# Every eighth token as a core's queries, with row products that leave out the queries that cannot see a tile

## The diff under test

Core c now takes the prompt tokens c, c+8, c+16, ... as its queries, and the host puts the outputs back in order. With that the position of a row of the other cores' tokens is nearly the same on all cores, and for each token tile there is a number of queries that see nothing of it on any core: SEEN_FROM = 0, 6, 24, 43, 61 for the five tiles. Products leave these queries out: the latent products of the scores (tiles 0 to 3) and of the latents run over 4 heads by 66, 60, 42, 23 and 5 queries instead of 4 by 66. The mask product comes first in a score tile, and it and the rotary product stay full. For the mixed token rows the weights are laid out by query and then head, so that the first queries are the first columns; a product begins at column 4 times Y_FROM = 0, 24, 72, 72, 72 and runs over 328, 304, 256, 256 and 256 columns. VectorE writes the weights in the new order by reading its bank across heads, and `results(h)` loads every fourth column of y as the stationary operand.

```diff
+SEEN_FROM = [max(0, -(-(t0 + 1 - KEPT - (CORES - 1)) // (CORES - 1))) for t0, _ in TILES]
...
+Y_FROM = [min(s, (RH * OWN + HK - 256) // RH) for s in SEEN_FROM]
...
-    krot, decay = p("key_rotary", [P, 2, T]), p("decay", [P, NT, RH, OWN])
+    krot, decay = p("key_rotary", [P, 2, T]), p("decay", [P, NT, OWN, RH])
...
-                mm(out, xh, a_hi[0:n, t, :], start=(t == 0), stop=False, skip_group_check=True)
-                mm(out, xl, a_hi[0:n, t, :], start=False, stop=False, skip_group_check=True)
-                last = mm(out, xh, a_lo[0:n, t, :], start=False, stop=(t == NT - 1), skip_group_check=True)
+                seen = slice(RH * Y_FROM[t], AN)
+                mm(out[:, seen], xh, a_hi[0:n, t, seen], start=(t == 0), stop=False, skip_group_check=True)
+                mm(out[:, seen], xl, a_hi[0:n, t, seen], start=False, stop=False, skip_group_check=True)
+                last = mm(out[:, seen], xh, a_lo[0:n, t, seen], start=False, stop=(t == NT - 1), skip_group_check=True)
...
-            rows = slice(h * OWN, (h + 1) * OWN)
+            rows = slice(h, RH * OWN, RH)
...
+            seen = slice(SEEN_FROM[t], OWN)
             for f in range(2):
                 wait(pe, s_scaled, 2 * t + f - 3)
                 to = pairs[t % 2][0:n, f, 0:HH * OWN]
+                mm(to.rearrange("p (h i) -> p h i", h=HH), ident_r[0:n, 0:n], mask_r[0:n, t, :].unsqueeze(1).to_broadcast([n, HH, OWN]), start=True, stop=False, skip_group_check=True)
                 for r in range(2):
-                    mm(to, c_t[:, r, t0:t0 + n], qa_t[:, r, HH * f:HH * f + HH, :].rearrange("p h i -> p (h i)"), start=(r == 0), stop=False)
-                mm(to.rearrange("p (h i) -> p h i", h=HH), ident_r[0:n, 0:n], mask_r[0:n, t, :].unsqueeze(1).to_broadcast([n, HH, OWN]), start=False, stop=False)
-                mm(to, kr_stack[:, t0:t0 + n], qr_stack[:, HH * f:HH * f + HH, :].rearrange("p h i -> p (h i)"), start=False, stop=True).then_inc(s_done, 1)
+                    mm(to.rearrange("p (h i) -> p h i", h=HH)[:, :, seen], c_t[:, r, t0:t0 + n], qa_t[:, r, HH * f:HH * f + HH, seen], start=False, stop=False, skip_group_check=True)
+                mm(to, kr_stack[:, t0:t0 + n], qr_stack[:, HH * f:HH * f + HH, :].rearrange("p h i -> p (h i)"), start=False, stop=True, skip_group_check=True).then_inc(s_done, 1)
...
-                    last = mm(bank(2 * f + r)[:, 0:HH * OWN], c_tok[0:n, t, r * P:(r + 1) * P], scores[0:n, t, f, :], start=(t == 0), stop=(t == NT - 1))
+                    seen = slice(SEEN_FROM[t], OWN)
+                    last = mm(heads_of(2 * f + r)[:, :, seen], c_tok[0:n, t, r * P:(r + 1) * P], scores[0:n, t, f, :].rearrange("p (h i) -> p h i", h=HH)[:, :, seen],
+                              start=(t == 0), stop=(t == NT - 1), skip_group_check=True)
...
-            V.scalar_tensor_tensor(a_tok[0:n, t, 0:RH * OWN], bank(t % 3)[0:n, 0:RH * OWN], r2_tok[0:n, t:t + 1],
-                                   decay[0:n, t].rearrange("p h i -> p (h i)"), ALU.mult, ALU.mult).then_inc(a_out, 1)
+            V.scalar_tensor_tensor(a_tok[0:n, t, 0:RH * OWN].rearrange("p (i h) -> p i h", h=RH), bank(t % 3)[0:n, 0:RH * OWN].rearrange("p (h i) -> p i h", h=RH), r2_tok[0:n, t:t + 1],
+                                   decay[0:n, t], ALU.mult, ALU.mult).then_inc(a_out, 1)
             if t == 0:
                 dve.wait_ge(a_out, 1)
-                V.tensor_copy(a_tok[:, 0, 0:RH * OWN].rearrange("p (h i) -> p h i", h=RH)[:, :, VROW], new_r[:]).then_inc(a_ready, 1)
+                V.tensor_copy(a_tok[:, 0, RH * VROW:RH * OWN], new_r[:]).then_inc(a_ready, 1)
...
-    own = N_META + ROWS * core + np.arange(ROWS)
+    own = N_META + core + CORES * np.arange(ROWS)
...
-    return out, krot.astype(f), _by_tile(decay.astype(f))
+    return out, krot.astype(f), _by_tile(np.ascontiguousarray(decay.swapaxes(1, 2)).astype(f))
```

More of the change, by code:

```diff
@@ L2086 @@
     latent = {k: np.stack([q["out_" + k] for q in r]) for k in ("ckv", "kr")}
-    whole = {k: np.concatenate([v[0, OWN:KEPT], v[:, 0:ROWS].reshape(SEQ, -1)]) for k, v in latent.items()}
+    whole = {k: np.concatenate([v[0, OWN:KEPT], v[:, 0:ROWS].swapaxes(0, 1).reshape(SEQ, -1)]) for k, v in latent.items()}
     states = np.stack([np.roll(q["out_st_s"], HK * (c % 2), axis=0).transpose(1, 0, 2)[(np.arange(RH) - c // 2) % RH] for c, q in enumerate(r)])
     final = np.stack([np.concatenate([r[2 * h]["out_st_p"], r[2 * h + 1]["out_st_p"]]) for h in range(RH)])
-    return (y[:, 0:ROWS].reshape(1, SEQ, D), y[:, NEW].reshape(NB, 1, D),
+    return (y[:, 0:ROWS].swapaxes(0, 1).reshape(1, SEQ, D), y[:, NEW].reshape(NB, 1, D),
             whole["ckv"][None, None], whole["kr"][None, None], final[None, None],
```

## The program it belongs to

```python
# retention, for a query i and the tokens j it sees (j <= i), per head
scores = einsum('bihd,bjhd->bhij', q, k) * decay      # decay is 0 for j > i
o      = einsum('bhij,bjhe->bihe', scores, v) + q S_prev * q_decay
# latent attention of the prompt, per head
s = einsum('bqhd,bkhd->bhqk', q, k) * scale
s = where(k_pos <= q_pos, s, -inf)
p = softmax(s); o = einsum('bhqk,bkhd->bqhd', p, v)
```

## Where the time went without the edit

| | |
|---|---|
| median of 3 runs | 366.3 us (366.16 to 366.45) |
| the profiled execution | 367.15 us, span of its slowest core 365.4 us |
| spans of the eight cores | 361.5 to 365.4 us |
| granted TensorE clock | 0.998 to 1.000 of full speed |
| busy TensorE, weight loads, VectorE, ScalarE, GpSimd | 94%, 72%, 73%, 38%, 11% of the span |
| moved by DMA | 84.59 MB, mean 232 GB/s |

### Profiler output for the unedited kernel

How to read it: one execution, slowest core, us unless ns; L and a number is a source line. 1 busy time by engine, 2 the same in 40 slices (tenths; PEclk the granted TensorE clock), 3 DMA queues, 4 the chain that set the end, 5 groups by cost and what they waited for, 6 DMA issues and landing times.

```text
span 365.4 us, 7578 instructions; the slowest of 8 cores (361.5 to 365.4 us)
## 1 busy us (share of the span) xinstructions
PE 345.1 (94%) x3068; PEld 261.7 (72%) x3068; DVE 267.1 (73%) x480; ACT 137.4 (38%) x313; POOL 39.0 (11%) x54
## 2 busy tenths in 40 slices
PE   0699999999999989999999999999999999999996
PEld 0599996458889868798788888566766655555553
DVE  2760699998886477699788898657212899999965
ACT  0858539575246679344334432030110111111100
POOL 0001319523005060000000000000000000000000
PEclk9999999999999999999999999999999999999999
DMA  7999738329007999789544429379677999999901
GB/s 156 341 336 353 272 116 241 119 69 315 37 2 231 310 296 333 232 289 333 189 154 138 145 74 314 139 235 309 228 268 226 351 332 337 346 341 342 351 32 29
DMA packets 15347, 84.59 MB, mean 232 GB/s; under 512 B 3118, under 2 KB 3792, under 8 KB 7120
## 3 DMA queue, kind: packets, MB, share of 16 engines
q1 hardware_dynamic: 14160, 79.39, 65.3%
q0 software_dynamic: 1152, 4.72, 3.9%
HBM read 83.15 MB, written 0.95 MB: 230 GB/s over the span
## 4 chain that ended last, share of the span: by engine, by line
PE 74%; DVE 15%; ACT 4%; issue 3%; DMA 2%; DVEq 0%; SPq 0%; ACTq 0%
PE pair L515 25%; PE pair L524 6%; PE pair L487 4%; PE pair L488 4%; PE pair L489 4%; PE pair L855 3%; DVE ring_lo L228 3%; PE pair L665 2%; PE pair L835 2%; DMA x_raw<-in_x_t 2%; DVE ret_keys_sin L1422 2%; PE pair L554 2%; PE pair L742 2%; PE pair L555 2%; PE pair L556 2%
## 5 line engine op out<-in xcount | busy, mean ns | idle before, releaser
L228 DVE TENSOR_TENSOR ring_lo<-ring_raw,ring_hi 128x2048 fp32r<-128x2048 f32 (+3 forms) x18 | 34.8, 1937 | 13.2 <-ACT ring_hi L223 13.2
L487 PE MATMUL pair<-wq_hi,page_t_hi 128*128 128x260 f32 x128 | 38.6, 301 | 0.3 <-issue 0.3
L488 PE MATMUL pair<-wq_hi,page_t_lo 128*128 128x260 f32 x128 | 36.2, 283 | 0.0
L489 PE MATMUL pair<-wq_lo,page_t_hi 128*128 128x260 f32 x128 | 36.2, 283 | 0.0
L1272 ACT ACTIVATE k_squares<-pair 128x512 f32<-128x512 f32 x32 | 19.2, 599 | 40.8 <-PE pair L489 39.1
L223 ACT ACTIVATE ring_hi<-ring_raw 128x2048 fp32r<-128x2048 f32 (+3 forms) x18 | 28.7, 1598 | 10.2 <-PE pair L574 5.3
L487 PEld LDWEIGHTS pair<-wq_hi,page_t_hi 128*128 128x128 f32 x128 | 24.1, 189 | 3.9 <-issue 2.1
L1620 DVE TENSOR_REDUCE page_ssq<-k_squares 128x8 f32<-128x512 f32 x32 | 21.7, 680 | 6.9 <-ACT k_squares L1272 6.9
L1558 DVE SCALAR_TENSOR_TENSOR fold<-ring_raw,padded,fold 128x512 f32<-128x512 f32 x30 | 22.5, 751 | 5.2 <-ACT padded L1336 3.8
L554 PE MATMUL pair<-ring_hi,x_hi 128*128 128x288 f32 (+1 forms) x40 | 12.9, 322 | 12.7 <-DVE ring_lo L228 12.7
L488 PEld LDWEIGHTS pair<-wq_hi,page_t_lo 128*128 128x128 f32 x128 | 24.1, 189 | 0.1
(11 more groups left out here) (393 smaller groups left out, 871.5 us busy)
## 6 DMA issues: line engine op xcount, KB each, us to landing
ring_raw<-in_w_up SPq DMA_DIRECT2D x6, 1024.0 KB, 10.4
ring_late<-in_w_down SPq DMA_DIRECT2D x5, 1024.0 KB, 17.7
ring_raw<-in_w_down SPq DMA_DIRECT2D x5, 1024.0 KB, 19.3
ring_raw<-in_w_rv SPq DMA_DIRECT2D x4, 1024.0 KB, 6.8
ring_raw<-in_w_rg SPq DMA_DIRECT2D x4, 1024.0 KB, 7.8
ring_raw<-in_w_gr SPq DMA_DIRECT2D x4, 1024.0 KB, 9.7
ring_late<-in_w_up SPq DMA_DIRECT2D x4, 1024.0 KB, 8.6
ring_mid<-in_w_gm SPq DMA_DIRECT2D x3, 1024.0 KB, 14.4
```

The costliest lines, as they stand in the source:

```text
L228: self.nc.vector.tensor_tensor(self.low_of(g)[:, cols], self.raw_of(g)[:, cols], self.high[g % self.HI][:, cols].bitcast(F32), ALU.subtrac ...
L487: mm(out, xh, wh, start=(n == 0), stop=False, skip_group_check=True)
L488: mm(out, xl, wh, start=False, stop=False, skip_group_check=True)
L489: last = mm(out, xh, wl, start=False, stop=(n == len(pairs_of) - 1), skip_group_check=True)
```

## Timing with the edit

Change in run time: -1.2%.

The changed kernel takes **361.9 us** (median of 4 runs, 361.82 to 362.29) where the kernel before takes 366.4 on the same chip: a ratio of 0.9878 with a 95% interval of 0.9862 to 0.9893, or 4.5 us less (3.9 to 5.1). The forecast was 362.6 us. The profiled execution took 361.95 us with a span of 360.2 on its slowest core; the eight spans lie between 356.9 and 360.2 and the granted clock between 0.998 and 1.000, so the difference is not one of the clock. All rows of after are from that core, number 4, unless another is named. The recorded chain of after covers only its last part, so its shares are not set beside the earlier trace rows; the stages are. On some chips a program on eight cores has disturbed executions, some 4% longer at a lower clock; the ratios leave them out.

What follows compares the result with a forecast made beforehand. TensorE was taken as the bound, with VectorE's queues limiting mixed rows and scores. Gains of 1.0 (mixed rows), 0 (results), 0.3 (scores) and 2.4 (latents) sum to 3.7 us: 366.3 becomes 362.6, own range 361.3 to 363.8, wider range 360.6 to 365.4.

Steps and rivals of the forecast that it cites:

- Mixed rows, 1.0 forecast: Mixed token rows: narrower products save 2.4 us over eight blocks, but VectorE's queue limits the gain to 1.0, bounds 0.6 and 1.7.
- The term of 0.7 us for reading the bank across heads: Mixed rows: VectorE's stepped bank read costs 0.18 us a weight product, four of them delaying block 0's later tiles by 0.7.
- the bound without the term, 1.7: Mixed rows: upper bound of the gain, with no penalty for VectorE's bank read across heads.
- Results, 0 forecast: Results: loading every fourth column as weights stays hidden beside the products and costs 0, bounds 0 and 10 us lost.
- the 2.1 from which it was to show: Results: a stepped weight load stays hidden until 2.1 times its present cost, then shows in the time.
- The first rival's own ground: Results: stepped weight loads set the pace; at four times the cost, 372.8 us; chance 0.16.
- Scores, 0.3 forecast: Scores: TensorE saves 1.7 us, but VectorE's list and the new token's maximum leave a gain of 0.3, bounds 0 and 1.7.
- Latents, 2.4 forecast: Latents: narrower passes save 0.65 us per half and block, bringing a gain of 2.4, bounds 1.0 and 2.9.
- The upper bound: Latents: gain of 2.9 if the drain before each 18-row tile shrinks as well.
- The price of 0.11 us for 92 columns: Scores and latents: the weight load is the floor, so a pass of 92 or 20 columns costs 0.11 us.
- The rival that narrow passes do not pay: Latents: short rows with gaps, read and written, run slower; latents give 1.0, time 364.0 us; chance 0.15.
- That of all columns counting: Mixed rows, scores, latents: all saved columns count, 2.4 + 1.7 + 2.6 = 6.7 us, time 359.6; chance 0.09.

Runs made afterwards that it cites:

- e4: Kernel before with the new token choice and the layout by query then head, every product full; ratio 1.0006 to before.
- e5: Kernel before with the new token choice, new layout and narrow mixed token rows, scores and latents full; ratio 0.9959 to before.
- e11: Changed kernel with GpSimd's square product held until VectorE has made the weights' low parts; ratio 0.9854 to before.
- e10: Changed kernel with results loading every eighth column of y, across two neighbouring blocks, instead of every fourth; one execution 361.5 us.
- e9: Changed kernel with results loading every second column of y as weights instead of every fourth; one execution 362.0 us.
- e7: Changed kernel with VectorE's scaling and maxima narrowed too, unseen scores set by one GpSimd memset during the pages; ratio 0.9881 to before.
- e2: Kernel before with only the new token choice and the narrow latents; ratio 0.9933 to before.
- e8: Changed kernel with mixed products narrowed further, to 328, 304, 232, 156 and 84 columns; ratio 0.9877 to before.
- e3: Kernel before with only the new token choice, narrow scores and the mask product moved to the front; ratio 0.9990 to before.
- e12: Changed kernel with both e7's narrowed VectorE scaling and maxima with GpSimd memset, and e11's held square product; ratio 0.9858 to before.

## Looking back

### Why the prediction was right, and where a step missed

The forecast was 3.7 us less than before; 4.5 were measured. By its own steps:

- **Mixed rows, 1.0 forecast; the step that missed.** The columns, VectorE's queue, and the wait of block 7 came as described. The term of 0.7 us for reading the bank across heads was mis-sized: it measured 0 (L1491 in after 0.49 us, e4 no change), and e5 and the cores with the long copy gain 1.8 (27.3 to 25.5). The nearest row, VectorE's stepped sum, was no measure for a bank read. That the bound without the term, 1.7, comes so near is in part luck: on core 7 of both, block 7 starts 23.18 us behind the first key product instead of 24.68, 1.5 sooner and not 1.7, as it started at 105.72 before and not at 105.9; the other 0.3 are block 7's own narrower products, which the sum left out.
- **The copy of 1.48 us was taken as fixed.** It is an accident of a few ns between two engines that falls out differently core by core: 6 of 8 cores had it before, 3 of 8 after. That is worth 0.7 us in the stage from core to core, and 1.0 to a held core in e11, which frees the subtraction too. What it is worth in the time is not shown: the slowest core of after had the short copy.
- **Results, 0 forecast.** The load got 1.5 times longer, near the 1.6 that the working allowed, under the 2.1 from which it was to show; it did show, by 0.12 us a head and 0.44 in all, and was lost again before the first page product (e10). The runs agree with the rule of the Trainium skill, Advanced Engine Details and Errata, section SBUF Cachelines, in direction and place (e9: two columns to a line are free; the step of 4 is not). The first rival's own ground, a load four times as long, is not there, and e4 shows no loss.
- **Scores, 0.3 forecast, 0.39 measured.** VectorE set the pace as described; TensorE's two waits sum to 0.8 us, and e7 gets 0.73 more by narrowing VectorE's work.
- **Latents, 2.4 forecast, 2.7 measured.** The upper bound had named the rest: before, four waits of 0.34 us stood at and behind the 18-row tiles of the first half in the record of weight loads; after, its 20 loads are one unbroken piece of 3.67 us. In the products' starts this is less: the three steps from the last full pass over an 18-row tile to the next product were 0.32, 0.33 and 0.31 us before, and are 0.20, 0.13 and 0.19, so such a tile gives 0.43 us where the sum had 0.33. The price of 0.11 us for 92 columns was no floor either: the two passes of a tile start 0.08 us apart. Over four 18-row tiles both make some 0.5 us more than the sum, and VectorE's second sum takes about 0.15 back, as it delays its product by 0.34 us and not by 0.2. Why the steps shrink so was not tried by itself.

The rival that narrow passes do not pay falls by e2. The slowing of products by a non-contiguous pattern, which the prediction cited for it from the Trainium skill, Advanced Engine Details and Errata, section PSUM Cachelines, does not show here: passes of 240, 168 and 92 columns with gaps in both operands start 0.20, 0.14 and 0.08 us apart, two cycles a column as before. That of all columns counting needed VectorE's queues to shift with TensorE; e8 and e3 show that they do not.

The parts add up: 2.46 + 0.37 + 1.50 = 4.3 us from e2, e3 and e5, each alone, beside 4.5 together.

### What to carry to other kernels

Where an engine is busy for all of a stage, ask what the other engines' queues would let it do if it were faster: here 0.8 us of what the scores saved, and most of what e8 saved, turned into waits for VectorE. There a product left out pays only when the work of the engine behind it is cut with it; in the latents, where TensorE sets the pace, it paid nearly in full. And a helper moved to GpSimd to make room may cost more where it meets VectorE than it saves. A new gap in TensorE may be paid twice, once as wait and once as a lower clock behind it.

### What the runs showed of the hardware

- A VectorE copy of 4 elements takes 0.17 us when it begins ahead of a GpSimd product or at most 5 ns behind it, and lasts to that product's end, up to 1.48 us, when it begins 6 ns or more behind (88 cores); a VectorE fold of 512 elements takes 2.38 us instead of 0.58 beside a GpSimd memset (e7, e12).
- A weight load of 66 32-bit columns takes 136, 138, 204 and 212 ns at steps of 1, 2, 4 and 8 columns, with products 0.118 to 0.128 us apart.
- A VectorE read of a bank with a step across heads takes the same 0.48 us as one in order.
- A gap of 1.50 us in TensorE was followed by the 1.2 GHz level on two of eight cores (e8), 0.08 and 1.24 us behind its end, and not on the other six.
